# Two-layer hybrid trunk: ScalarE's function tables loaded by hand at five places

### Which function is being tuned?

```python
def rmsnorm(x, g):
    y = x * lax.rsqrt(jnp.mean(x * x, axis=-1, keepdims=True) + EPS)
    return y * g

for i in range(2):
    # forgetting attention (log_sigmoid gates), block-sparse attention, dilated attention,
    # an RMSNorm of each group of heads, one output projection
    x = x + hybrid_mixer(rmsnorm(x, g_mix), w_in, b_f, mix_gain, w_out, cos, sin)
    h = rmsnorm(x, ffn_norms[i])
    if i == 0:
        x = x + (silu(h @ w1) * (h @ w3)) @ w2                  # d_ff = 3584
    else:
        # softmax over each token's top 2 of 8 experts, each a SwiGLU like the dense one
        x = x + moe_swiglu(h, w_router, we1, we3, we2)
return rmsnorm(x, final_norm)
```

### Which lines change?

```diff
+EXP_AND_LN, SILU = 6, 18
...
+            def functions(number):
+
+                act.add_instruction(mybir.InstLoadActFuncSet(name=nc.get_next_instruction_name(), act_func_set_id=number))
+
...
+            functions(EXP_AND_LN)
             mixer(0)
             n0 = FFN0[0]
             copy_transposed(2, (2, 3))
             root(2, rstd_x)
+            functions(SILU)
             act.wait_ge(rstd_ready, 3)
             for m in range(4, 2 * PER_FFN + 4):
 
```

### What did one profiled run look like?

How to read it: one execution, slowest core, us unless ns; L and a number is a source line. 1 busy time by engine, 2 the same in 40 slices (tenths; PEclk the granted TensorE clock), 3 DMA queues, 4 the chain that set the end, 5 groups by cost and what they waited for, 6 DMA issues and landing times.

```text
span 1657.2 us, 21156 instructions
## 1 busy us (share of the span) xinstructions
PE 1567.2 (95%) x7128; PEld 1198.3 (72%) x7128; DVE 1253.3 (76%) x1544; ACT 1057.1 (64%) x1258; POOL 18.8 (1%) x47
## 2 busy tenths in 40 slices
PE   5997999999899779999999999999999999999994
PEld 4776788887777657777777777777777777777772
DVE  5665654544566579889988988988998998998993
ACT  4553444444356347777777777777777777776772
POOL 0010000000001000000000000000000000000000
PEclk9997999999899779999999999999999999999998
DMA  9432555555333139999999999998998998998980
GB/s 324 142 123 64 190 179 179 190 189 178 105 129 109 64 115 332 372 335 330 366 334 332 364 350 322 363 368 301 363 367 300 372 361 301 370 363 305 367 316 28
DMA packets 197585, 437.75 MB, mean 264 GB/s; under 512 B 10132, under 2 KB 26516, under 8 KB 197396
## 3 DMA queue, kind: packets, MB, share of 16 engines
q1 hardware_dynamic: 196516, 433.31, 74.2%
q0 software_dynamic: 1008, 3.67, 0.6%
HBM read 435.91 MB, written 1.05 MB: 264 GB/s over the span
## 4 chain that ended last, share of the span: by engine, by line
PE 84%; DVE 7%; issue 4%; ACT 3%; DMA 1%; DVEq 0%; ACTq 0%; SPq 0%
PE bank L1070 26%; PE bank L1072 25%; PE bank L1071 25%; DVE w_lo L330 2%; PE bank L1306 2%; PE bank L1233 1%; ACT w_hi L325 1%; DVE x_res L1001 1%; DVE hid L776 1%; PE bank L1316 1%; PE bank L1167 1%; PE bank L1154 1%; PE bank L1153 1%; DMA const<-in_const 1%; PE bank L1056 1%
## 5 line engine op out<-in xcount | busy, mean ns | idle before, releaser
L330 DVE TENSOR_TENSOR w_lo<-raw,w_hi 128x1024 fp32r<-128x1024 f32 x820 | 989.6, 1223 | 242.2 <-ACT w_hi L325 228.2
L325 ACT CAST w_hi<-raw 128x1024 fp32r<-128x1024 f32 x820 | 854.5, 1051 | 399.2 <-PE bank L1072 395.7
L1070 PE MATMUL bank<-w_hi,hT_hi 128*112 128x512 f32 (+1 forms) x1376 | 560.7, 408 | 10.8 <-DVE hidT_lo L906 3.6
L1072 PE MATMUL bank<-w_hi,hT_lo 128*112 128x512 f32 (+1 forms) x1376 | 544.6, 396 | 0.0
L1071 PE MATMUL bank<-w_lo,hT_hi 128*112 128x512 f32 (+1 forms) x1376 | 544.1, 395 | 0.0
L1070 PEld LDWEIGHTS bank<-w_hi,hT_hi 128*112 128x112 f32 (+1 forms) x1376 | 248.4, 181 | 99.1 <-issue 17.5
L1072 PEld LDWEIGHTS bank<-w_hi,hT_lo 128*112 128x112 f32 (+1 forms) x1376 | 247.9, 180 | 72.7
L1071 PEld LDWEIGHTS bank<-w_lo,hT_hi 128*112 128x112 f32 (+1 forms) x1376 | 248.8, 181 | 66.9 <-issue 2.0
L1070 PE MATMUL bank<-w_hi,hidT_hi 128*112 128x512 f32 (+1 forms) x560 | 221.7, 396 | 4.1 <-DVE hidT_lo L906 4.1
L1072 PE MATMUL bank<-w_hi,hidT_lo 128*112 128x512 f32 (+1 forms) x560 | 221.5, 396 | 0.0
L1071 PE MATMUL bank<-w_lo,hidT_hi 128*112 128x512 f32 (+1 forms) x560 | 220.8, 394 | 0.0
(11 more groups left out here) (172 smaller groups left out, 758.9 us busy)
## 6 DMA issues: line engine op xcount, KB each, us to landing
raw<-in_l_we SPq DMA_DIRECT2D x336, 1024.0 KB, 5.2
raw<-in_l_w SPq DMA_DIRECT2D x42, 1024.0 KB, 5.1
raw<-in_l_w_in SPq DMA_DIRECT2D x32, 512.0 KB, 6.6
raw<-in_l_w_in SPq DMA_DIRECT2D x8, 1024.0 KB, 5.4
raw<-in_l_w_out SPq DMA_DIRECT2D x8, 1024.0 KB, 5.1
const<-in_const SPq DMA_DIRECT2D x1, 1168.5 KB, 9.1
x_res<-in_x SPq DMA_DIRECT2D x1, 1024.0 KB, 5.1
gain<-in_l_norm_mix POOLq DMA_DIRECT2D x2, 512.0 KB, 6.7
```

Of the source, the lines that this page charges most:

```text
L325: act.copy(w_hi[:, m % CUT_SLOTS, :], raw_half(m)).then_inc(hi_done, 1)
L330: dve.tensor_tensor(w_lo[:, m % CUT_SLOTS, :], raw_half(m), w_hi[:, m % CUT_SLOTS, :].bitcast(F32), ALU.subtract).then_inc(cut_done, 1)
L1070: pe.matmul(out, a_hi, hi, start=first, stop=False)
L1072: return pe.matmul(out, a_lo, hi, start=False, stop=last)
```

### How long did it take before?

| | before |
|---|---|
| median of 3 runs | 1657.91 us (1657.37 to 1660.15) |
| time of the profiled execution | 1658.99 us |
| span of the profiled execution | 1657.2 us |
| TensorE (PE) busy | 1567.2 us, 95% |
| PE weight load (PEld) busy | 1198.3 us, 72% |
| VectorE (DVE) busy | 1253.3 us, 76% |
| ScalarE (ACT) busy | 1057.1 us, 64% |
| mean granted TensorE clock | 0.97 of full speed |
| HBM traffic | 437.75 MB, 264 GB/s over the span |
| chain that ended last | PE 84%, DVE 7%, issue 4%, ACT 3%, DMA 1% |

### What happened to the run time?

Change in run time: -0.53%.

| | before | after |
|---|---|---|
| median, 5 runs of each | 1657.91 us (1656.90 to 1660.15) | 1648.63 us (1648.52 to 1650.17) |
| span of the profiled execution | 1657.2 us | 1648.4 us |
| ACT busy | 1057.1 us | 1023.0 us |
| ratio after to before | | 0.9947 (95%: 0.9937 to 0.9958) |

The kernel is 0.53% faster: 9.3 us by the medians, 8.8 us by the two profiled spans. 34 us of ACT's busy time went, so about a quarter of it came back as time.

A forecast was written before the change was run, and what follows sets the result against it. The prediction took TensorE to bound the kernel where the change acts, with ACT in its shadow. It summed 6.0 us outside the experts and 3.6 in the loop to 9.6 off 1657.9: 1648.3 us, range 1644.0 to 1653.0.

The forecast's parts named there:

- Most of ACT's saved time brings nothing: Whole kernel: ACT loses 28 of 33 table loads, 36 us of its time, most of which should bring nothing.
- The mixers' roots: Roots of the two token mixers: without the load between Ln and Exp, each gives its full 1.28 us.
- The router's root: Root ahead of the router: loses loads of 2.56 us, 2.2 counted, as the router's product may become the later arrival.
- The first root: Kernel's first root: gives perhaps 0.6 of 1.28 us, since weights arriving by DMA limit what follows.
- The root ahead of the dense block: Ahead of the dense block: a Silu load moves behind the root, overlapping DVE's Newton step; gain 0.6 us, half a load.
- The loop: Expert loop: buffered weights hide nearly all of some 18 us of loads; six waits on hidT_lo return 3.6 us.
- The forget gates and the final norm: Loads at the forget gates and at the final norm: counted as nothing.
- The rival, a lower clock once the waits are gone: Experts' 1030 us: TensorE granted about 1.5% less clock, 15 us lost, 1663 us; chance of slower 0.02.

### Why the prediction came out right in its sum, and wrong in three terms

The main cause, outright: the gain has two halves of about the same size. Inside the expert loop, two table loads of 1283 ns each at the start of each trip made ACT late by 2.6 us, VectorE behind it, and TensorE waited for hidT_lo, the low part of the hidden activations that VectorE cuts; six of the loop's seven trips took 766.1 us before, 761.3 after, and 765.9 with the two loads alone put back. Outside the loop, loads stood between Ln and Exp of roots that TensorE waits for; with those and all others outside the loop put back the kernel took 1652.6 us, 0.28% more than without.

- **The time.** Forecast 1648.3 us, 9.6 less than before; measured 1648.6 us, 9.3 less. The sum is that close by luck in part, because two errors nearly cancelled: about 1.3 us too little for the loop, about 2 too much outside.

- **Most of ACT's saved time brings nothing.** Right. Of 34 us of busy time some 9 came back. With one load put back at the start of each trip through the expert loop, six trips took 761.9 us for 761.3, and with two, one at the start and one in the middle, 761.4.

- **The mixers' roots give all of their load, 1.28 us each.** Right: from the Ln at the end of each mixer to TensorE's first transpose it took 4.41 us before, 3.14 after, and 4.42 with the load put back. Nothing overlaps there: Ln, Exp, Newton step, scaling and transpose wait for each other.

- **The router's root gives 2.2 of its 2.56 us.** This step failed. It gave 0.55: 16.69 us from the residual add ahead of the router to the first expert's gather before, 16.14 after, 16.68 with the loads put back. The prediction took a link of the chain of waits for a time that can be taken out, and feared the router's product as the next to arrive. The next to arrive was VectorE itself: it does two cuts of weights (2.35 us) while ACT computes the root, and they ended at 597.64 us, 0.45 us before the Newton step that followed. That 0.45 stood in the trace of before as VectorE's wait for ACT, and was about all there was to gain.

- **The first root gives 0.6 us.** It gave 0.5 as far as the first product, and nothing that lasted. TensorE's first transposes started 1.3 us earlier (15.33 us for 16.64), but the first product only 0.5 us (20.91 for 21.42): the changed kernel's chain there runs through weights that arrive by DMA at 16.01 us, which bears out the reason that the prediction gave. Its products then followed each other by 0.43 us instead of 0.23 from 20.91 to 26.83 us and again from 34.12 to 37.11, and before only from 31.39 to 36.71. So the transposes of the first projected block began at 49.48 us in the changed kernel and at 48.80 before. Five further kernels with the same program in that part began them between 48.13 and 49.81 us: this stage moves by more than the root's load from one kernel or execution to the next, so what that load is worth in the whole time can't be read from it.

- **The root ahead of the dense block gives 0.6 us.** It gave 0.8: 3.91 us from square to first cast before, 3.13 after. The Silu load now behind the root (185.80 to 187.08 us) overlaps the Newton step (185.81 to 186.57) for more than half of its length. The root at the start of the second layer, which lost two loads as well, stands in none of the prediction's terms; from the first product behind it to the next scaling on ACT, some 20 us later, TensorE lists no wait, before or after.

- **The loop gives 3.6 us, 0.6 a trip.** The mechanism was right, its size was not: six trips lost 4.9 us, 0.81 each. 0.6 us is what the trace lists as idle before the matmul that waits. A matmul is listed as busy for 0.39 us though the next may start 0.23 us behind it, so of each wait 0.16 us lie under the busy time of the matmul before: it started 1.00 us behind its predecessor before and 0.23 after, which is 0.77. Counting starts would have given 4.6 us.

- **Why two loads cost 0.8 us and not 2.6, and one costs nothing.** Lateness first uses up the pauses that ACT and VectorE have. Without loads VectorE pauses 0.85 us for a cast of ACT shortly before it makes hidT_lo; with one load at the start of the trip 0.23 us are left of the pause, and hidT_lo is done at the same point of the trip, 29.13 us in; with two VectorE has no pause left, and hidT_lo is done 29.91 us in. One load leaves no wait; two leave 0.8 us; with four, in the two trips that kept the full clock, a trip took 130.29 us, 3.41 more than with none, which is 0.81 and the two further loads in full. With one of two loads moved to the middle of the trip the cost was gone; ACT pauses there some 0.3 us behind most casts, and catches up.

- **The forget gates and the final norm give nothing.** For the final norm the traces bear it out: VectorE multiplies by the gain while ACT works, and its Newton step starts 0.03 us behind those products, before and after. The stretch from the last scatter to the last scaling took 18.7 us before, 18.2 after, and between 18.3 and 19.4 in six kernels with loads put back, of which only one, at 18.5, had a load between Ln and Exp there. For the forget gates nothing contradicts it, but no run put their loads back alone.

- **The rival, a lower clock once the waits are gone.** It did not happen: the expert trips ran at a granted clock of 1.00 before and after. The opposite showed when waits were made longer: with four loads at the start of a trip, TensorE waited some 3.0 us in each, and four of six trips lost clock.

The Trainium skill, ScalarE: Activation LUTs, section What ACT_TABLE_LOAD costs, gives about 1283 ns for a load and about 1380 ns of draining besides. The trace agrees with the first, to the nanosecond, and not with the second: Exp started 1.52 us behind Ln with a load between and 0.25 without, so the switch cost 1.27 us; the measurement decides. The Trainium skill, ScalarE activation tables: per-element evaluation and per-set limits, section Table sets in the compiler and the runtime, says that the back end places loads block by block. The trace of before agrees: the body of the loop begins with a load of its own ahead of a cast, seven times in all, whatever the trip before had left loaded.

### What carries over to other kernels?

Before counting a link of the chain as gain, look at what the engine that waits there was doing: its listed idle time in front of that instruction, 0.45 us at the router, was close to the 0.55 that came back; the 2.56 us of its two loads on the chain were not. For TensorE compare starts of matmuls, not listed idle time, which hides 0.16 us of each wait here. In a streaming loop, ask where in a trip an engine is late and how far it runs ahead: one load of 1.28 us was free, the second within five microseconds cost 0.8 us, two more their full length where the clock held, and a second one in the middle of the trip nothing.

### What did the runs show of the hardware beyond that?

TensorE's clock fell behind waits of a few microseconds, but not behind each of them. In the expert trips with four loads at the start TensorE waited some 3.0 us for hidT_lo; behind that wait the granted clock fell in four of six trips, in one of them to 0.66 over five microseconds, with matmuls following each other by 0.43 us instead of 0.23, which is the step from 2.4 to 1.2 GHz. These trips took 1.5 to 2.5 us more than the two at full clock. Ahead of the loop kernels with the same program differ in this too: at the end of the dense block TensorE waited 2.78 us for hidT_lo in the changed kernel and in the one with two loads put back in the loop, and in the products behind it, between 412 and 418 us, the granted clock was 0.72 in the first and 1.00 in the second:

```profile
412.00:418.00 6.00, 6.00 (x21) 4.71 (x20) 0.81 (x1) 1.87 (x2) 0.00 (x0) 0.72 0.05 17
```

```profile
412.00:418.00 6.00, 6.00 (x27) 4.83 (x26) 1.23 (x1) 2.56 (x3) 0.00 (x0) 1.00 0.08 8
```

The row of the granted clock does not show every such stretch: from 20.91 to 26.83 us of the changed kernel the products also followed each other by 0.43 us, and it reads 1.00 there; no run says why.

Six kernels with one program up to the first gather reached it at 599.70, 600.66, 600.66, 600.79, 602.14 and 602.26 us. Stretches of half pace differ between them; whether these account for all of it was not worked out. A gain of a microsecond in that part can't be read from the time at which one pair of traces reaches the gather; it can be read from the stage itself, as with the roots at the ends of the mixers, 4.41 us before and 3.14 after.
